# Key weights of the cross attention as the stationary operand, in 128x128 blocks

### Which function is being tuned?

```python
def cross_attention(x, mem_k, mem_v, wq, wo):
    q = (x @ wq).reshape(B, T, MEM_HEADS, MEM_HEAD_DIM)          # 4 heads of 512
    s = jnp.einsum('bqhd,bkhd->bhqk', q, k).astype(F32) * (MEM_HEAD_DIM ** -0.5)
    p = jax.nn.softmax(s, axis=-1).astype(x.dtype)
    o = jnp.einsum('bhqk,bkhd->bqhd', p, v).reshape(B, T, D_MODEL)
    return o @ wo
# prompt: mem_k = mem_prompt @ xa_wk, 2048 x 2048 for each of two layers
```

### Which lines change?

For a key tile TensorE now loads 128x128 blocks of the weights, high and low, and moves the 104 columns of the pair past each: 4 output blocks x 4 query blocks x 2 parts are 32 matmuls of 104 columns, into one bank of 4 x 104 columns. ScalarE's copy to SBUF and the 4 turning matmuls are gone. VectorE adds the two halves while it writes QLX. A chunk's slot is free when the whole tile is done; its high parts are released in the last output block. The work between the tiles stands one tile earlier. Both layers are changed; the other products are as they were.

```diff
+            def key_product(i, l=l):
+
+                c, p = chunk[f"wk{l}", i], post[f"wk{l}", i]
+                free_post(p)
+                for half in range(2):
+                    pe.wait_ge(chunk_split, 2 * SPLIT_NUMBER[c] + half + 1)
+                x = [stationary(f"wk{l}", i, 0, kk) for kk in range(4)]
+                for m in range(4):
+                    out = ps[:, post_bank(p), m * PAIR:(m + 1) * PAIR]
+                    high = lambda kk: WHIGH[:, high_slot(c, kk // 2), 512 * (kk % 2) + m * P:512 * (kk % 2) + (m + 1) * P]
+                    low = lambda kk: WLOW[:, raw_slot(c), 512 * kk + m * P:512 * kk + (m + 1) * P]
+                    for kk in range(4):
+                        read = MM(out, high(kk), x[kk], start=(kk == 0), stop=False)
+                        if m == 3 and kk % 2:
+                            read.then_inc(chunk_used, 1)
+                    for kk in range(4):
+                        last = MM(out, low(kk), x[kk], start=False, stop=(kk == 3))
+                last.then_inc(post_ready, 1)
+
             pe.wait_ge(post_used, post[f"wq{l}", 3] + 1)
             for i in range(16):
-                run_tile(f"wk{l}", i, lambda: wk_behind(i))
-            transpose_tile(f"wk{l}", 15)
-            scores(1, 3)
+                key_product(i)
+                for work in behind.get(i, ()):
+                    work()
...
             for i in range(16):
-                evacuate(f"wk{l}", i, then=FOLDING)
+                ahead(chunk[f"wk{l}", i], FOLDING)
...
+        def folded(p, dst):
+            dve.wait_ge(post_ready, p + 1)
+            halves = ps[:, post_bank(p), 0:4 * PAIR].rearrange("p (k h n) -> p k n h", k=4, h=2)
+            V.tensor_reduce(dst, halves, AX.X, ALU.add).then_inc(post_used, 1)
...
             for i in range(16):
-                ahead(last_chunk(tile[f"wk{l}", i]), FOLDING)
-                copied(transposed_queries)(post[f"wk{l}", i])
+                ahead(chunk[f"wk{l}", i], NEXT)
+                folded(post[f"wk{l}", i], transposed_queries(post[f"wk{l}", i]))
```

More of the change, by code:

```diff
@@ L82, in __init__ @@
             for i in range(16):
-                self.linear(f"wk{l}", i + 1, 1, start=i)
+                self.stream(f"wk{l}", i + 1, start=i)
+                self.post(f"wk{l}", i + 1, start=i)
                 if i in PM_BEHIND:
@@ L302, in used @@
                 return sem(s), n
+        for l in range(DEPTH):
+            if chunk[f"wk{l}", 0] <= c <= chunk[f"wk{l}", 15]:
+                return post_ready, post[f"wk{l}", c - chunk[f"wk{l}", 0]] + 1
         return chunk_used, 2 * SPLIT_NUMBER[c] + 2
@@ L701, in means @@
                 last.then_inc(post_ready, 1)
[L704 to L711, removed]
+            behind = {2: [lambda: scores(0, 0)], 4: [lambda: scores(0, 1)], 6: [lambda: scores(0, 2)],
+                      8: [lambda: scores(0, 3)], 10: [lambda: scores(1, 0)], 11: [lambda: probabilities(0)],
+                      12: [lambda: means(0), lambda: means(1), lambda: scores(1, 1)],
+                      13: [lambda: means(2), lambda: means(3)], 14: [lambda: scores(1, 2)], 15: [lambda: scores(1, 3)]}
@@ L712, in wk_behind @@
+            pe.wait_ge(post_used, post[f"wq{l}", 3] + 1)
+            for i in range(16):
+                key_product(i)
                 for work in behind.get(i, ()):
                     work()
-            pe.wait_ge(post_used, post[f"wq{l}", 3] + 1)
-            for i in range(16):
-                run_tile(f"wk{l}", i, lambda: wk_behind(i))
-            transpose_tile(f"wk{l}", 15)
-            scores(1, 3)
             def wv_second():
@@ L937, in _ @@
             for i in range(16):
-                evacuate(f"wk{l}", i, then=FOLDING)
+                ahead(chunk[f"wk{l}", i], FOLDING)
                 if i == 10:
                     exponentials(0)
-                if i in (13, 14):
-                    high(post[f"pm{l}", 2 * i - 26])
-                    high(post[f"pm{l}", 2 * i - 25])
+                if i in (12, 13):
+                    high(post[f"pm{l}", 2 * i - 24])
+                    high(post[f"pm{l}", 2 * i - 23])
             exponentials(1)
@@ L1381, in transposed_queries @@
                 n = i % 8 // 2
-                return QLX[i // 8][:, 4 * n:4 * n + 4, i % 2, :], post_view(p)
+                return QLX[i // 8][:, 4 * n:4 * n + 4, i % 2, :]
             def probabilities(pair, l=l):
```

### What does the profiler show before the change?

One profiled execution on the slowest core, in us unless ns is written; L12 is line 12 of the kernel. 1 busy time (PEld: TensorE's weight loads), 2 busy tenths in 40 slices (PEclk: granted clock), 3 DMA queues, 4 the chain that ended last, 5 costly groups with the idle time before them and its releaser, 6 DMA issues.

```text
span 1506.1 us, 15009 instructions; the slowest of 8 cores (1494.1 to 1506.1 us)
## 1 busy us (share of the span) xinstructions
PE 1261.5 (84%) x5510; PEld 851.1 (57%) x5510; DVE 1215.0 (81%) x1295; ACT 1010.2 (67%) x1213; POOL 84.0 (6%) x92
## 2 busy tenths in 40 slices
PE   5999679899988999878778869999978877777786
PEld 5787446687655766655344446786545544544343
DVE  5867999766997887877777789768999887877777
ACT  4637668766865876766666638767868777766664
POOL 1000300002012000000000030002020000000000
PEclk9999799998777999979999969999989999999998
DMA  9982999998999999999999999997999999999994
GB/s 274 337 303 100 280 331 325 336 335 265 323 335 336 306 334 332 340 331 341 341 346 343 344 333 337 341 324 255 335 341 341 341 340 338 338 338 342 339 341 156
DMA packets 38493, 478.92 MB, mean 318 GB/s; under 512 B 4562, under 2 KB 4690, under 8 KB 6850
## 3 DMA queue, kind: packets, MB, share of 16 engines
q1 hardware_dynamic: 36000, 463.52, 91.6%
q0 software_dynamic: 2160, 14.01, 2.9%
q10 hardware_dynamic: 260, 0.43, 0.1%
HBM read 476.00 MB, written 1.95 MB: 317 GB/s over the span
## 4 chain that ended last, share of the span: by engine, by line
DMA 36%; PE 35%; DVE 22%; ACT 4%; issue 2%; POOL 1%; SPq 1%; DVEq 0%; ACTq 0%
DMA RAW<-in_w_layer 30%; DVE WLOW L1079 16%; PE ps L423 10%; PE ps L424 9%; PE ps L440 3%; ACT WHIGH L764 3%; PE ps L699 2%; DMA RAW<-in_w_pool 2%; PE ps L677 2%; DMA RAW<-in_w_memory 2%; PE ps L509 1%; PE ps L511 1%; PE ps L510 1%; PE ps L484 1%; PE ps L485 1%
## 5 line engine op out<-in xcount | busy, mean ns | idle before, releaser
L1079 DVE TENSOR_TENSOR WLOW<-RAW,WHIGH 128x1024 fp32r<-128x1024 f32 x874 | 1023.6, 1230 | 168.2 <-ACT WHIGH L764 167.6
L764 ACT ACTIVATE WHIGH<-RAW 128x1024 fp32r<-128x1024 f32 x874 | 857.7, 1047 | 240.1 <-DMA RAW<-in_w_layer 197.4
L423 PE MATMUL ps<-WHIGH,QS 128*104 128x512 f32 x720 | 314.7, 437 | 68.0 <-DVE WLOW L1079 56.8
L424 PE MATMUL ps<-WLOW,QS 128*104 128x512 f32 x720 | 297.3, 413 | 0.0
L423 PE MATMUL ps<-WHIGH,HS 128*104 128x512 f32 x512 | 231.4, 452 | 75.9 <-DVE WLOW L1079 73.1
L423 PEld LDWEIGHTS ps<-WHIGH,QS 128*104 128x104 f32 x720 | 128.7, 179 | 167.7 <-DVE WLOW L1079 92.3
L424 PE MATMUL ps<-WLOW,HS 128*104 128x512 f32 x512 | 214.0, 418 | 0.0
L423 PEld LDWEIGHTS ps<-WHIGH,HS 128*104 128x104 f32 x512 | 92.4, 180 | 187.1 <-DVE WLOW L1079 144.4
L424 PEld LDWEIGHTS ps<-WLOW,QS 128*104 128x104 f32 x720 | 129.1, 179 | 36.2
L423 PE MATMUL ps<-WHIGH,XS 128*104 128x512 f32 x304 | 132.7, 436 | 17.7 <-DVE WLOW L1079 12.6
L424 PE MATMUL ps<-WLOW,XS 128*104 128x512 f32 x304 | 126.9, 418 | 0.0
(11 more groups left out here) (197 smaller groups left out, 918.4 us busy)
## 6 DMA issues: line engine op xcount, KB each, us to landing
RAW<-in_w_layer SPq DMA_DIRECT2D x160, 2048.0 KB, 28.5
RAW<-in_w_memory SPq DMA_DIRECT2D x32, 2048.0 KB, 23.2
RAW<-in_w_first SPq DMA_DIRECT2D x42, 1024.0 KB, 17.6
RAW<-in_w_mem_out SPq DMA_DIRECT2D x4, 2048.0 KB, 19.7
MEM_V<-in_mem_v POOLq DMA_DIRECT2D x2, 2048.0 KB, 16.3
MEM_KT<-in_mem_kt POOLq DMA_DIRECT2D x2, 2048.0 KB, 18.2
RAW<-in_w_pool SPq DMA_DIRECT2D x2, 2048.0 KB, 30.1
XW_RAW<-in_x_window SPq DMA_DIRECT2D x4, 520.0 KB, 10.4
```

Of the source, the lines that this page charges most:

```text
L423: MM(out, x, high, start=(j == 0 and kk == 0), stop=False)
L424: last = MM(out, x, low, start=False, stop=(j == per - 1 and kk == 3))
L764: A(WHIGH[:, high_slot(c1, half), 0:width], RAW[:, raw_slot(c1), half * width:(half + 1) * width], ACT.Copy).then_inc(chunk_high, 1)
L1079: V.tensor_tensor(WLOW[:, raw_slot(c1), cols], RAW[:, raw_slot(c1), cols], WHIGH[:, high_slot(c1, half), 0:width].bitcast(f32), ALU.subtra ...
```

### What were the times without the change?

| what | us |
|---|---|
| median of 3 runs | 1505.89 (1504.58 to 1509.74) |
| profiled execution | 1507.84, span 1506.1 (cores 1494.1 to 1506.1) |
| TensorE matmul busy | 1261.5 (84%) |
| VectorE busy | 1215.0 (81%) |
| ScalarE busy | 1010.2 (67%) |
| HBM | 476.00 MB read, 317 GB/s over the span |
| chain that ended last, by engine | DMA 36%, PE 35%, DVE 22%, ACT 4% |

### Faster or slower?

New time over old: 1.0529, so slower.

The changed kernel took 1605.09 us (median of 5 runs, 1579.97 to 1616.08), against 1509.74 before in the same series: 1.0529 times the time before, 95% interval 1.0441 to 1.0618. The interval counts undisturbed runs alone, which is why it lies under the ratio of the two medians. The profiled execution took 1599.49 us, its slowest core 1597.7.

A forecast was written before the change was run, and what follows sets the result against it. It took TensorE to bound the key stage: each tile drops the 0.82 us turn but grows 0.6 to 0.9 us net, 19 to 29 us over 16 tiles and two layers, taken as +23: 1529 us, range 1500 to 1550.

The forecast's parts named there:

- TensorE bounds the key stage: Key stage, window at 300 us: TensorE busy all 15 us at full clock, VectorE 3 us and ScalarE 4 us to spare.
- ScalarE's dropped copy is worth nothing: Key stage: dropping ScalarE's copy frees nothing, since ScalarE has 4 us to spare in the 15 us window.
- VectorE's addition stays hidden: Key stage: VectorE's added halves, a little dearer than the copy they replace, stay hidden; VectorE has 3 us to spare.
- the weight load, not the 104 moved columns, sets the distance of the narrow matmuls: Key tiles: loading 128x128 weights is the floor for each of 32 matmuls, 103 to 113 ns apart.
- the prediction added 23: Whole kernel: +23 us, nearly all of the 19 to 29 us that 16 tiles and two layers add.
- the price of a narrow matmul: Key tiles: 103 to 113 ns each, taken from the plain fp32 turn (103) and means (113).
- the forecast was 3.3 to 3.6: One key tile on TensorE: 3.3 to 3.6 us against 2.70 before, 0.6 to 0.9 more.
- The branch that named the right time: Key tiles: short fp32r matmul itself slow, say 180 ns, kernel ends near 1600 us; no chance of its own given.
- nearly all of the stage's growth: Key stage to kernel end: later slot releases delay loads and the stages behind; +23 us of 19 to 29 arrives.

### Why was the prediction wrong?

**What held.** The prediction said that TensorE bounds the key stage, that ScalarE's dropped copy is worth nothing and that VectorE's addition stays hidden. The trace after agrees: TensorE was busy for all 15 us of the windows from 270 to 375 us, and VectorE, with additions of 592 ns each, waited 121.1 us for TensorE ahead of them. It also said that the weight load, not the 104 moved columns, sets the distance of the narrow matmuls, at 103 to 113 ns. At full clock that is right: the changed kernel's last two tiles of layer 1 had the full clock and took 112 ns a matmul, and with the same loads but 200 columns moved behind each nearly the whole stage did: a tile took 3.57 us against 2.70 before, and the kernel 1525.27 us, 1.0188 times the kernel before. That is 28 us more, where the prediction added 23.

**The step that failed.** The term that was mis-sized is the price of a narrow matmul, 103 to 113 ns. The 113 ns came from the products of the probabilities with the memory, plain fp32 with 104 columns, in a burst of 3.62 us at full clock. The prediction carried them over to a stage of about 70 us that consists mostly of such loads, and with them took the full clock for granted, naming no reason but that TensorE had it before. TensorE was as busy as before, but on the slowest core the granted clock of the changed kernel's key stage was 0.50 from 272 to 289 us, 0.57 to 0.71 in the 15 us windows from 285 to 390 us, and in layer 1 0.50 from 990 to 1095 us. At 0.50 a matmul took 213 ns and a tile 6.83 us, where the forecast was 3.3 to 3.6. With the 512-column matmuls the clock had been 1.00 from 285 to 345 us.

**The main cause of the measured loss.** In both kernels the key stages begin at the lower clock, behind a wait, or reach it within 3 us. The 512-column moves of the kernel before bring it up; the changed kernel's 104 columns behind each 128-column load do not. In its profiled execution all 16 key stages (8 cores, two layers) stayed at 0.50 until their first scores, three tiles in, and the slowest core stayed at 0.50 to 0.71, window by window, through most of both. Moving 200 columns behind the very same loads brought the clock to 1.00 within 7 us on every core, and the kernel from 1.0529 to 1.0188 times the time before (medians 1605.09 and 1525.27 us, each beside its own runs of the kernel before). The converse holds too: the kernel before with only its key moves cut from 512 columns to 64, each with its own load, had 0.50 over whole 15 us windows and took 1820.21 us. Of the excess of about 5.3%, then, 1.9% stays at full clock, 32 loads in place of 8 and the turn, and the remaining 3.4% is the clock.

**How the rise and fall look.** Before the change, the wide matmuls of layer 0 start 0.43 us apart, and after fourteen of them 0.23 to 0.24 (timeline of TensorE, kernel before):

```profile
278.26 0.63 PE L423 MATMUL ps<-WHIGH,QS 128*104 128x512 f32 x1
278.69 0.56 PE L424 MATMUL ps<-WLOW,QS 128*104 128x512 f32 x1
279.08 0.39 PE L423 MATMUL ps<-WHIGH,QS 128*104 128x512 f32 x1
279.32 0.40 PE L424 MATMUL ps<-WLOW,QS 128*104 128x512 f32 x1
```

After it, on core 0, three tiles of narrow matmuls with no idle time, 20 us, did not raise the clock; eight matmuls of 256 columns did, to 0.81 (213 to 133 ns), and during the next two tiles of narrow ones it fell back. A clock of 1.00 that was reached behind the scores did not fall back: on each of the other seven cores one of the two key stages rose to 1.00 behind its first scores and kept it, with the same narrow matmuls, to its last tiles. Core 4 in layer 0, and in its last row in layer 1 (changed kernel, windows, columns as above):

```profile
276.00:292.00 16.00, 16.00 (x77) 16.00 (x77) 5.72 (x6) 4.91 (x5) 0.00 (x0) 0.50 1.00 344
300.00:315.00 15.00, 15.00 (x123) 14.31 (x121) 11.14 (x12) 7.24 (x8) 0.00 (x0) 1.00 0.74 273
315.00:330.00 15.00, 15.00 (x128) 14.63 (x128) 9.30 (x13) 6.67 (x7) 0.00 (x0) 1.00 0.58 204
1035.00:1050.00 15.00, 15.00 (x68) 14.54 (x67) 6.29 (x8) 3.91 (x4) 0.00 (x0) 0.50 0.38 141
```

Such a stage took 90.3 to 91.9 us, the others 124.1 to 134.5. Every core had at least one of the slow kind; core 0 had two, and it is the slowest. So the narrow matmuls did not always run at half clock; what they did not do on any core is lift it out of the lower level before the first scores. Why one stage rose to 1.00, another to 0.81 and others hardly at all is not shown.

The Trainium skill (page "TensorE: Matmul & The Clock Gate", section "Why this matters for your kernels") advises to keep TensorE busy without a break to reach the full clock. The trace of this case shows that busy was not enough here: 17.00 of 17 us busy, and 0.50.

**The load floor.** At the lower clock a matmul with a load of 128 columns took 213 ns, and with only 64 columns moved behind a load of 104 it took 173; 213 x 104 / 128 = 173. The Trainium skill (page "TensorE: Matmul & The Clock Gate", section "Part 2: What happens when you issue a matmul") says that a weight load's time goes with its columns, not its rows. For the columns the runs agree, 213 and 173 ns; all these loads have 128 rows.

**The branch that named the right time.** The prediction gave about 1600 us for the case that the short fp32r matmul is itself slow, some 180 ns. The time came out there by luck, by another mechanism: it is the clock that is slow, and longer matmuls behind the same loads ran faster.

**How much reached the end.** The prediction took nearly all of the stage's growth. With the clock back, by the 200-column matmuls, that was so: 26.7 us of growth in the key stages, some 28 us in the kernel. In the changed kernel the stages grew by 119.5 us and the span by 91.6; 24 us came back behind them. The traces suggest that the transfers of weights had run ahead: at the end of the key stage of layer 0 the DMA share was 0.14 (360 to 375 us), with the slots full, where before it was still about 1.0 (330 to 345 us), so the next stages began with more weights on hand. No run tried that part by itself.

### What carries over to other kernels?

Before you turn a matmul so that the large operand becomes stationary (the one that is loaded), price it by loads: 32 loads of 128 columns cost more here than 8 moves of 512 columns and the turn together, 3.57 against 2.70 us, even at full clock. Then take the price from a stretch of the same kind and length: the burst of 3.6 us here ran at the clock that the wide matmuls around it had, while a stage of mostly short moves that began at the lower level stayed there. Where a stage shows a busy TensorE, read the granted clock beside it, and on more than one core.

### What was not expected of the hardware?

- TensorE ran at 0.50 of its clock while it was busy 17.00 of 17 us. Adding work of no use, 96 more columns a matmul, made a tile go from up to 6.83 to 3.57 us.
- The same narrow matmuls kept 1.00 where the clock had come up: in the same execution one key stage of core 4 took 91.4 us and the other 132.2.
- The distance of such matmuls is nearly a fixed number of clocks, 256 to 268 for a load of 128 fp32r columns: 213 ns at 0.50, 133 ns at 0.81, 112 ns at 1.00.
